# A hybrid attention and pooling layer: two PSUM banks for the attention output, with the transposes moved to the bank of the norm sums

## The chip, the cores and the metric

One Trainium2 chip, all 8 of its cores. Each core computes an eighth of the tokens and writes its own outputs; no core waits for another. The metric is the device time of the slowest core in microseconds (us). Engines are called by the names of the profile: PE (TensorE; PEld are its weight loads), DVE (VectorE), ACT (ScalarE), POOL (GpSimd) and SP (SyncE, which only issues transfers here).

## The reference

One layer of a decoder, with a prompt of 16,384 tokens (2,048 a core) and 128 samples of one token each (16 a core):

```
h = RMSNorm(x);  z = h @ w_in                 # 1024 -> 2304 columns
z = [q 8x64 | k 2x64 | v 2x64 | gate_attn 512 | u 512 | gate_pool 512]
A: attention over the last 128 keys and the own block, per-head RMS norm of q and k,
   a sink per head in the softmax's denominator, blocks of 128 queries
B: trailing means of u over 2/4/8/16 positions minus u, a 128x128 map per group, a scale
y = x + concat(A * silu(gate_attn), B * silu(gate_pool)) @ w_out
```

Beside y the last keys, values and u rows of the prompt are returned, and for the samples the caches shifted by one. The samples attend over their own cached 128 keys and values.

## The kernel before

**Tiles and phases.** A core's 2,048 tokens are four tiles of 512, ahead of them a halo of 128 tokens, of which only k, v and 16 columns of u are needed. For tile t, `B_steps` projects and `A_steps` attends. `B_steps` has three lists. G1: four `x_stage` calls (one for each 128 tokens), then k, v and the four q groups. G2: the attention gates. G3: u and the pool gates. `A_steps` has P1 (attention: 8 steps of scores and PV, and after every second one `attn_epi`), P2 (pooling) and P3 (output projection with residual). The program runs G of tile 0, then P1, P2, P3 of tile t merged with G1, G2, G3 of tile t+1. The samples' steps are appended to G3 of tile 3. For the last tile P2 comes first and the output blocks stand in P1.

**x_stage (L435 to L460).** Load 512 KB into one of three xb buffers, Square on ACT with a row sum (L444, its full-size output is thrown into the hn buffer), Ln and Exp for the row's scale (L446, L448), normalization on DVE into one of two hn buffers (L450), eight transposes on PE into one bank (L454), and a copy to hT (L457). hT has two large slots, one for every second tile.

**A projection group** is eight matmuls of 128x512 into bank B0 or B1 in turn (L467). q and k then take `_qk_norm`: Square on ACT (L478), a block-ones matmul into B2 (L479), Ln and Exp on ACT (L481, L483), one multiply on DVE (L485). sq, lnb and B2 are single. v is transposed through B2 (L515) and copied to Vall (L519). Gates are a SiLU on ACT (L544, L549), u a copy (L535). SiLU belongs to another activation table than Ln and Exp.

**Attention.** For a block of 128 queries and half of its heads: scores into B4 and B5 (L559), exp on ACT (L566) into one of four PT buffers, masks on DVE (L577; L570 and L573 in the first block), then in `attn_pv` denominators into B7 (L588) and PV products into B6 (L596). After both halves `attn_epi` adds the sink (L604, reads B7), takes 1/x by Ln and Exp on ACT (L607, L608), multiplies B6 into oT (L609) and gates oT on POOL (L611). rden and oT are single, and kTn and Vall are each one resource for all tiles. Output blocks go to (B6, B7) and (B4, B5) in turn, in the last tile to (B0, B1) and (B2, B3) (L663), and DVE adds the residual xr (L675, two buffers); pooling's small matmul uses B4 and B5, in the last tile B2 and B3 (L649).

**Order.** `S.add` records an operation with the names that it reads and writes and a modelled cost. `_deps` makes dependencies in program order: a write waits for the last writer and all readers of that name since. A PSUM bank is one name. `_list_schedule` then orders everything: in simulated time it takes next the operation that could start first, with a modelled extra of 1.4 us where ACT would have to change its table and 0.1 where PE changes its mode. Every engine runs its own list in that fixed order, and waits on semaphores. A changed dependency can thus change the order of all engines.

## Time and profile before

| | |
|---|---|
| median of 2 runs | 380.22 us (379.57 to 380.86) |
| the profiled execution | 380.38 us, span 378.4 us (core 0, the slowest; cores 373.9 to 378.4) |
| mean granted clock of PE on core 0 | 0.894 |
| PE busy | 300.7 us, 79% of the span |
| ACT, DVE, POOL busy | 165.8, 163.1, 81.3 us |
| HBM | 37.38 MB read, 11.21 MB written |

The span runs from the first to the last instruction. PE is the busiest engine, but matmuls are pipelined and their ends are modelled, so 79% is not 79% of its peak; a stage must be read from its own waits. "issue" in the chain of waits is time in which an engine waited for nothing that the profile shows. The granted clock is 1.00 at 2.4 GHz and 0.50 at 1.2 GHz.

### The profile page before, as it was taken

Reading aid. Unit: us, or ns where it says so; the run is one execution under the profiler, and the core shown is the slowest. Engines: PE = TensorE matmul, PEld = TensorE weight load, DVE = VectorE, ACT = ScalarE, POOL = GpSimd, SP = SyncE. Lnnn points to the kernel's source line nnn. Section 1 sums busy time; section 2 is a strip of 40 time slices with the busy share of each in tenths; the row PEclk is TensorE's granted clock in tenths of the full one; section 3 lists DMA queues with packets and bytes.
Section 4 is the critical chain, followed back from the end, with each engine's and each line's share of the span. In section 5 each row is a group of like instructions: output and inputs, shape, how many; then the busy total and the mean of one; then the engine's idle time right before and its main releaser. Section 6 shows DMA issues by size and latency. Waiting matters only on the chain.

```text
span 378.4 us, 5873 instructions; the slowest of 8 cores (373.9 to 378.4 us)
## 1 busy us (share of the span) xinstructions
PE 300.7 (79%) x1839; PEld 146.1 (39%) x1865; DVE 163.1 (43%) x276; ACT 165.8 (44%) x332; POOL 81.3 (21%) x84
## 2 busy tenths in 40 slices
PE   0136768899687899985878999986789999868993
PEld 0035333333343344443434344433333444645341
DVE  1405356210587723017756422226572215718842
ACT  1515268523978522244455621165654224663110
POOL 8000002240013346000113613001162400104510
PEclk9999696999959999997666999997899999855899
DMA  7999998980030002997460024330000304300235
GB/s 181 279 232 154 232 164 210 176 152 1 2 118 2 2 3 17 187 228 123 68 256 1 3 75 149 111 121 5 0 3 0 95 18 175 112 7 2 59 106 235
DMA packets 23404, 38.43 MB, mean 102 GB/s; under 512 B 5951, under 2 KB 15455, under 8 KB 23327
## 3 DMA queue, kind: packets, MB, share of 16 engines
q1 hardware_dynamic: 8207, 30.06, 25.5%
q0 software_dynamic: 15168, 8.00, 18.6%
q8 instruction: 16, 0.26, 0.3%
q14 instruction: 13, 0.11, 0.1%
HBM read 37.38 MB, written 11.21 MB: 128 GB/s over the span
## 4 chain that ended last, share of the span: by engine, by line
PE 54%; ACT 13%; DVE 11%; issue 11%; DMA 8%; POOL 2%; DVEq 0%; ACTq 0%; SPq 0%; POOLq 0%
PE B L467 31%; PE B L663 11%; DMA win<-w_in 7%; PE B L588 3%; ACT PT L566 3%; DVE PT L577 2%; ACT lnb L481 2%; PE B L559 2%; ACT lnb L483 2%; DVE rden L604 2%; PE B L596 2%; PE B L454 2%; DMA xr<-xh 2%; DVE qTn L485 2%; DVE ysb L675 1%
## 5 line engine op out<-in xcount | busy, mean ns | idle before, releaser
L467 PE MATMUL B<-hT,win 128*128 128x512 bf16 (+2 forms) x749 | 178.1, 351 | 23.6 <-DMA win<-w_in 10.4
L467 PEld LDWEIGHTS B<-hT,win 128*128 128x128 bf16 x768 | 68.8, 104 | 102.8 <-issue 51.6
L663 PE MATMUL B<-wout,mixT 128*128 128x512 bf16 x251 | 75.7, 379 | 1.6 <-DVE oT L609 1.0
L611 POOL TENSOR_TENSOR mixT<-oT,sga 128x512 bf16<-128x512 f32 x16 | 21.9, 1370 | 166.5 <-DVE oT L609 153.2
L675 DVE TENSOR_TENSOR ysb<-B,xr 128x512 f32<-128x512 f32 (+1 forms) x34 | 23.1, 687 | 49.5 <-PE B L663 34.8
L566 ACT ACTIVATE PT<-B 128x512 bf16<-128x512 f32 x64 | 35.7, 596 | 18.6 <-PE B L559 13.7
L577 DVE TENSOR_TENSOR PT<-PT,cstb 128x512 bf16<-128x512 bf16 x60 | 32.5, 560 | 23.6 <-ACT PT L566 22.5
L454 PE MATMUL B<-cstb,hn 128*128 128x128 bf16 (+1 forms) x144 | 21.7, 250 | 21.8 <-DVE hn L450 14.9
L663 PEld LDWEIGHTS B<-wout,mixT 128*128 128x128 bf16 x256 | 24.5, 97 | 30.9 <-issue 4.8
L450 DVE SCALAR_TENSOR_TENSOR hn<-xb,st,nwb_s 128x1024 bf16<-128x1024 f32 (+1 forms) x18 | 23.0, 1281 | 20.0 <-ACT st L448 20.0
L457 DVE COPY hT<-B 128x1024 bf16<-128x1024 bf16 (+1 forms) x18 | 11.9, 660 | 45.4 <-PE B L467 23.0
L559 PE MATMUL B<-qTn,kTn 64*128 64x256 bf16 x128 | 21.0, 319 | 12.6 <-ACT PT L566 9.3
L588 PE MATMUL B<-PT,onesb 128*64 128x256 bf16 x128 | 25.7, 331 | 5.1 <-DVE PT L577 3.9
L626 POOL TENSOR_TENSOR pta<-uT 128x527 f32<-128x527 f32 x16 | 17.0, 1065 | 48.3 <-ACT uT L535 35.4
L596 PE MATMUL B<-PT,Vall 128*64 128x128 bf16 x256 | 27.0, 258 | 0.3 <-DVE oT L609 0.2
L444 ACT ACTIVATE hn<-xb 128x1024 bf16<-128x1024 f32 (+1 forms) x18 | 19.0, 1057 | 16.8 <-PE B L454 7.3
L549 ACT ACTIVATE sgp<-B 128x512 f32<-128x512 f32 x16 | 9.6, 597 | 33.6 <-PE B L467 33.6
L478 ACT ACTIVATE sq<-B 128x512 bf16<-128x512 f32 (+1 forms) x21 | 12.3, 585 | 26.0 <-PE B L467 25.9
L535 ACT ACTIVATE uT<-B 128x512 f32<-128x512 f32 x16 | 9.6, 597 | 31.6 <-PE B L467 29.2
L454 PEld LDWEIGHTS B<-cstb,hn 128*128 128x128 bf16 (+1 forms) x144 | 12.8, 112 | 26.0 <-issue 24.4
L596 PEld LDWEIGHTS B<-PT,Vall 128*64 128x64 bf16 x256 | 20.3, 133 | 3.3 <-issue 3.0
L626 POOL TENSOR_TENSOR ptb<-pta 128x525 f32<-128x525 f32 (+1 forms) x16 | 17.9, 1116 | 11.7 <-DVE dT L633 10.3
(109 smaller groups left out, 270.7 us busy)
## 6 DMA issues: line engine op xcount, KB each, us to landing
xb<-xh SPq DMA_DIRECT2D x17, 512.0 KB, 7.8
xr<-xh SPq DMA_DIRECT2D x16, 512.0 KB, 5.7
y<-ysb SPq DMA_DIRECT2D x16, 512.0 KB, 3.3
win<-w_in POOLq DMA_DIRECT2D x9, 512.0 KB, 35.9
wout<-w_out POOLq DMA_DIRECT2D x8, 256.0 KB, 11.1
nks<-ck SPq DMA_DIRECT2D x1, 1016.0 KB, 16.5
nvs<-cv SPq DMA_DIRECT2D x1, 1016.0 KB, 10.9
nwb_s<-nwb SPq DMA_DIRECT2D x1, 512.0 KB, 5.9
```

The costliest lines, as they stand in the source:

```text
L450: S.add("dve", lambda e: e.scalar_tensor_tensor(out=H[0:rows, :], in0=X[0:rows, :], scalar=ST[0:rows, 2:3], in1=nwb[0:rows, :], op0=ALU.mu ...
L454: S.add("pe", lambda e, k=k: e.transpose(B3h[:, k * 128:k * 128 + rows], H[0:rows, k * 128:(k + 1) * 128], identb[0:rows, 0:rows]), r=[rh, ...
L467: S.add("pe", lambda e, k=k, b_=b_: e.matmul(B[b_][:, 0:T], win[:, k, j * 128:(j + 1) * 128], hT[hT_slot][:, k, 0:T], start=(k == 0), stop ...
L559: S.add("pe", lambda e, hp=hp, sb_=sb_, pc=pc, kc=kc, h=h: e.matmul(sb_[:, pc * 256:(pc + 1) * 256].rearrange("p (c q) -> p c q", c=2), kT ...
L566: S.add("act", lambda e, sb_=sb_, pt=pt: e.activation(out=pt[:].rearrange("p a c q -> p (a c q)"), in_=sb_[:], func=AF.Exp, scale=0.125), ...
L577: S.add("dve", lambda e, pt=pt: e.tensor_tensor(out=pt[:], in0=pt[:], in1=mask_pc.unsqueeze(2).to_broadcast([128, 2, 2, 128]), op=ALU.mult ...
L588: S.add("pe", lambda e, hp=hp, pt=pt, pc=pc, h=h: e.matmul(B[7][hp, cp * 256:(cp + 1) * 256].rearrange("p (c q) -> p c q", c=2), onesb[:, ...
L596: S.add("pe", lambda e, hp=hp, pt=pt, pc=pc, ci=ci, c=c, vb=vb, h=h: e.matmul(B[6][hp, c * 128:(c + 1) * 128], Vall[:, vb, 64 * h:64 * h + ...
L611: S.add("pool", lambda e: e.tensor_tensor(out=mixT[:, 0:4, q0:q0 + 128], in0=oT[:].rearrange("p (c q) -> p c q", c=4), in1=sga[:, :, q0:q0 ...
L626: S.add("pool", lambda e, dst=dst, src=src, lo2=lo2, sh=sh: e.tensor_tensor(out=dst[:, lo2:16 + T], in0=src[:, lo2:16 + T], in1=src[:, lo2 ...
L663: S.add("pe", lambda e, nh=nh, m=m, bk=bk: e.matmul(B[bk][0:rows, :], mx[:, m, col0:col0 + rows], wout[:, m, nh * 512:(nh + 1) * 512], sta ...
L675: S.add("dve", lambda e, nh=nh, bk=bk: e.tensor_tensor(out=Y[0:rows, nh * 512:(nh + 1) * 512], in0=B[bk][0:rows, :], in1=XR[0:rows, nh * 5 ...
```

## The change

The transposes of `x_stage` and of the samples' key cache, and the copies that read them, move from B3 to B2 (the name `B3h` stays, the bank under it changes). B3 becomes a second output bank for PV: in all tiles but the last, odd blocks of 128 queries write and read B3 and even ones B6. The samples' PV moves from B3 to B0. No operation is added or removed.

```diff
-        B3h = B[3][:].bitcast(BF16)
+        B3h = B[2][:].bitcast(BF16)
...
             for k in range(8):
                 S.add("pe", lambda e, k=k: e.transpose(B3h[:, k * 128:k * 128 + rows],
                                                        H[0:rows, k * 128:(k + 1) * 128], identb[0:rows, 0:rows]),
-                      r=[rh, "cstb"], w=["B3"], c=0.1)
+                      r=[rh, "cstb"], w=["B2"], c=0.1)
             S.add("dve", lambda e: e.tensor_copy(
                 out=hT[hT_slot][:, :, col0:col0 + rows],
                 in_=B3h[:].rearrange("p (k t) -> p k t", k=8)[:, :, 0:rows]),
-                r=["B3"], w=[f"hT{hT_slot}"], c=0.7)
+                r=["B2"], w=[f"hT{hT_slot}"], c=0.7)
...
-        def attn_pv(bi, cp, vblk):
+        def attn_pv(bi, cp, vblk, ob=6):
...
-                            B[6][hp, c * 128:(c + 1) * 128], Vall[:, vb, 64 * h:64 * h + 64], pt[:, pc, ci, :],
+                            B[ob][hp, c * 128:(c + 1) * 128], Vall[:, vb, 64 * h:64 * h + 64], pt[:, pc, ci, :],
                             start=(pc == 0), stop=(pc == 1), tile_position=(0, 64 * h)),
-                            r=[rpt, "Vall"], w=["B6"], c=0.06, pm=2)
+                            r=[rpt, "Vall"], w=[f"B{ob}"], c=0.06, pm=2)
-        def attn_epi(bi):
+        def attn_epi(bi, ob=6):
...
-            S.add("dve", lambda e: e.tensor_tensor(out=oT[:], in0=B[6][:], in1=rden[:], op=ALU.mult),
-                  r=["B6", "rden"], w=["oT"], c=0.65)
+            S.add("dve", lambda e: e.tensor_tensor(out=oT[:], in0=B[ob][:], in1=rden[:], op=ALU.mult),
+                  r=[f"B{ob}", "rden"], w=["oT"], c=0.65)
...
+            def obank(bi):
+                return 6 if (last or bi % 2 == 0) else 3
...
-                return lambda: attn_pv(bi, cp, 1 + ti * 4 + bi)
+                return lambda: attn_pv(bi, cp, 1 + ti * 4 + bi, obank(bi))
...
-                    P1.append(lambda bi=sc[s][0]: attn_epi(bi))
+                    P1.append(lambda bi=sc[s][0]: attn_epi(bi, obank(bi)))
```

In the samples' steps the key-cache transposes (L821) and their copy (L823) get the name B2, and the samples' PV matmuls (L903, L908) and the multiply that reads them (L919) get B[0] and the name B0.

## Rows read from the trace of the kernel before

**Rows 1.** The page's chain of waits, shares of the span by engine.
```profile
PE 54%; ACT 13%; DVE 11%; issue 11%; DMA 8%; POOL 2%; DVEq 0%; ACTq 0%; SPq 0%; POOLq 0%
```

**Rows 2.** Five stretches: length, busy us of PE, PEld, DVE, ACT, POOL, clock, DMA.
```profile
46.10:69.30 23.20, 16.96 (x89) 7.78 (x90) 11.98 (x15) 17.70 (x37) 5.02 (x9) 0.85 1.03 193
...
92.70:131.20 38.50, 31.07 (x220) 15.45 (x222) 26.78 (x46) 28.70 (x58) 8.04 (x6) 0.87 0.10 30
131.20:165.60 34.40, 34.17 (x154) 15.04 (x158) 7.04 (x14) 8.27 (x13) 11.21 (x11) 1.00 0.58 102
165.60:214.70 49.10, 38.91 (x245) 19.47 (x247) 29.60 (x47) 27.15 (x50) 11.20 (x11) 0.76 0.41 99
...
247.70:286.10 38.40, 29.87 (x198) 13.93 (x200) 21.80 (x37) 23.22 (x41) 11.26 (x11) 0.91 0.07 19
```

**Rows 3.** Line 596, what PE's idle time ahead of it ended with.
```profile
  DVE oT L609: 0.2, 1
```

**Rows 4.** Order of time, one block change in tile 2: start, us, instruction.
```profile
258.79 0.60 PE L588 MATMUL B<-PT,onesb 128*64 128x256 bf16 x4
...
259.64 0.68 DVE L609 TENSOR_TENSOR oT<-B,rden 128x512 f32<-128x512 f32 x1
...
260.46 0.27 PE L596 MATMUL B<-PT,Vall 128*64 128x128 bf16 x2
...
261.77 0.60 ACT L566 ACTIVATE PT<-B 128x512 bf16<-128x512 f32 x1 [1.93 <-PE B L596]
```

**Rows 5.** Order of time, 160 to 192 us: tile 2's k projection beside tile 1's attention.
```profile
165.62 0.60 ACT L478 ACTIVATE sq<-B 128x512 bf16<-128x512 f32 x1 [0.27 <-PE B L467]
...
169.69 1.06 ACT L444 ACTIVATE hn<-xb 128x1024 bf16<-128x1024 f32 x1
...
171.62 1.28 DVE L450 SCALAR_TENSOR_TENSOR hn<-xb,st,nwb_s 128x1024 bf16<-128x1024 f32 x1 [2.61 <-ACT st L448]
...
172.83 0.68 DVE L675 TENSOR_TENSOR ysb<-B,xr 128x512 f32<-128x512 f32 x1
...
176.64 0.58 PE L559 MATMUL B<-qTn,kTn 64*128 64x256 bf16 x2 [1.77 <-DVE ysb L675]
...
177.34 1.01 PE L821 MATMUL B<-cstb,ckb 128*128 128x128 bf16 x8
...
188.18 0.74 DVE L485 SCALAR_TENSOR_TENSOR kTn<-B,cstf,lnb 128x512 bf16<-128x512 f32 x1
```

**Rows 6.** Order of time, the same place one tile later (tile 3, tile 2's attention).
```profile
249.39 0.39 PE L559 MATMUL B<-qTn,kTn 64*128 64x256 bf16 x4
...
258.97 0.75 DVE L485 SCALAR_TENSOR_TENSOR kTn<-B,cstf,lnb 128x512 bf16<-128x512 f32 x1
```

**Rows 7.** Transfers issued from 155 to 157 us: count, KB, us to landing.
```profile
xr<-xh SPq DMA_DIRECT2D x1, 512.0 KB, 15.7
```

**Rows 8.** Chain of waits in order of time, 92 to 112 us.
```profile
102.50 1.29 DVE hn L450
...
103.92 1.01 PE B L454 x8
```

**Rows 9.** ACT in order of time, tile 0's q norms and first gate.
```profile
53.07 1.06 ACT L444 ACTIVATE hn<-xb 128x1024 bf16<-128x1024 f32 x1 [2.95 <-PE B L454]
...
54.12 0.58 ACT L478 ACTIVATE sq<-B 128x512 bf16<-128x512 f32 x1
...
66.75 0.69 ACT L481 ACTIVATE lnb<-B,cstf 128x512 f32<-128x512 f32 x1 [0.27 <-PE B L479]
...
69.56 0.60 ACT L544 ACTIVATE sga<-B 128x512 f32<-128x512 f32 x1
```

**Rows 10.** PE in order of time: ten projection matmuls, then eight transposes.
```profile
155.65 2.32 PE L467 MATMUL B<-hT,win 128*128 128x512 bf16 x10
...
174.26 0.61 PE L454 MATMUL B<-cstb,hn 128*128 128x128 bf16 x8 [2.08 <-DVE hT L457]
```

**Rows 11.** DVE in order of time at the start: tile 0's first block, the halo's V.
```profile
28.34 0.69 DVE L457 COPY hT<-B 128x1024 bf16<-128x1024 bf16 x1 [10.44 <-PE B L454]
...
29.20 0.28 DVE L519 CAST Vall<-B 128x128 bf16<-128x128 f32 x1
```

More of the change, by code:

```diff
@@ L821, in f @@
                 add("pe", lambda e, b=b, i=i: e.transpose(B3h[:, i * 128:(i + 1) * 128], ckb[:, b, :], identb),
-                    r=["ckb", "cstb"], w=["B3"], c=0.08)
+                    r=["ckb", "cstb"], w=["B2"], c=0.08)
             add("dve", lambda e: e.tensor_copy(out=KT[:, q8 * 8:(q8 + 1) * 8, :],
                                                in_=B3h[:].rearrange("p (b j) -> p b j", b=8)),
-                r=["B3"], w=["KT"], c=0.7)
+                r=["B2"], w=["KT"], c=0.7)
         return f
@@ L903, in f @@
             add("pe", lambda e: e.matmul(
-                B[3][hp, 0:64].rearrange("p (b c) -> p b c", b=N), vsb[:, 64 * h:64 * h + 64],
+                B[0][hp, 0:64].rearrange("p (b c) -> p b c", b=N), vsb[:, 64 * h:64 * h + 64],
                 pnb[:, h].rearrange("p c b -> p b c"), start=True, stop=False, tile_position=(0, 64 * h),
-                skip_group_check=True), r=[f"pnb{h}", "vsb"], w=["B3"])
+                skip_group_check=True), r=[f"pnb{h}", "vsb"], w=["B0"])
             for b in range(N):
                 add("pe", lambda e, b=b: e.matmul(
-                    B[3][hp, b * 4:(b + 1) * 4], cvb[:, b, 64 * h:64 * h + 64], PTs[:, h, b, :],
+                    B[0][hp, b * 4:(b + 1) * 4], cvb[:, b, 64 * h:64 * h + 64], PTs[:, h, b, :],
                     start=False, stop=(b == N - 1), tile_position=(0, 64 * h), skip_group_check=True),
-                    r=[f"PTs{h}", "cvb"], w=["B3"])
+                    r=[f"PTs{h}", "cvb"], w=["B0"])
         return f
@@ L918, in s_epi @@
         add("dve", lambda e: e.reciprocal(out=rdens[:], in_=rdens[:]), r=["rdens"], w=["rdens"], c=0.5)
-        add("dve", lambda e: e.tensor_tensor(out=oTs[:], in0=B[3][:, 0:64].rearrange("p (b c) -> p b c", b=N),
-                                             in1=rdens[:], op=ALU.mult), r=["B3", "rdens"], w=["oTs"])
+        add("dve", lambda e: e.tensor_tensor(out=oTs[:], in0=B[0][:, 0:64].rearrange("p (b c) -> p b c", b=N),
+                                             in1=rdens[:], op=ALU.mult), r=["B0", "rdens"], w=["oTs"])
         add("dve", lambda e: e.tensor_tensor(out=mixTs[:, 0:4, 0:N], in0=oTs[:].rearrange("p b c -> p c b"),
```

## The prediction

> **What bounds the kernel now.** I read the chain of waits first, by engine. TensorE has little over half of it; ScalarE, VectorE and unexplained issue time have a good third together [rows 1]. So the kernel is neither bound by TensorE throughout nor by one other engine, and I cut the span into stages with the table of stretches [rows 2]. The reader is to see two kinds. From 131.2 to 165.6 us (gates and pooling inputs of tile 1 beside tile 0's output projection) TensorE is busy 34.17 of 34.40 us at full clock: whatever is added there is paid in full. In the stages that hold attention or the q and k norms, TensorE is idle a fifth of the time or more: 6.2 of 23.2, 7.4 of 38.5, 10.2 of 49.1 and 8.5 of 38.4 us. There the time is the length of a chain over PE, ACT and DVE. The change touches both kinds.
>
> **The intended edit, a second PV bank.** Before it, the next block's PV matmuls may not write B6 until L609 has read it. By the list of releasers TensorE was idle for that only 0.2 us in all [rows 3], but that counts only stalls where nothing else stood in the queue. The order of time in tile 2 shows more [rows 4]: the denominators (L588) run from 258.79 to 259.39, L609 ends at 260.32, L596 starts at 260.46, and the exponential at 261.77 then waits 1.93 us for L596 to release its PT buffer. With a bank of its own L596 could start at 259.39, 1.07 us sooner. There are nine such block changes in tiles 0 to 2 (three each; the last tile stays on B6). In three of the nine L596 starts within 0.15 us of L609's end, as here; in the others something else comes later. Bounds: 0 (the denominator bank B7, rden and oT stay single) and 9 x 1.07 = 9.6 us. I take two thirds of the three tight ones, **-2 us**: B7 still has to be read by L604 first.
>
> The Trainium skill (Perfetto Trace Analysis, Matmuls) says that independent matmul groups should rotate through different banks so that an evacuation overlaps the next group. Row and rule agree for PV, but the same sentence speaks against B2, where transposes and norm now take turns; by it alone, with -2 for PV, the added terms below and no gain from the transposes that leave, the sum would be 380.4 - 2 + 9.3 = 387.7.
>
> **The larger edit: transposes on B2.** B2 is also the bank of the q/k norm sums (L479, read by L481) and of the V transposes (L515, read by L519). The planner keeps program order per bank name. So block transposes (L454) of tile t+1 may no longer run before the last q norm of tile t has been read. Before the change they did: tile 3's first three blocks after the hoisted one, the sample block and the key cache went through the stage of 165.6 to 214.7 us. They move behind q, into the stages where TensorE is full. What they leave:
>
> *Stage of 165.6 to 214.7.* The k projection is squared at 165.62, but the first scores start only at 176.64, released by the evacuation L675 of the previous output block; L675 stood in VectorE's queue among the x blocks' L450 and L457 (Square at 169.69, L450 at 171.62, waiting 2.61 us for its statistics) [rows 5]. In tile 2's stage, with no x block in it, the first scores come at 249.39, 1.7 us after the stage opens, and kTn is written at 258.97, 11.3 us in, against 188.18, 22.6 us in [rows 5, 6]. Not all of the 11.0 us can go: the residual xr issued between 155 and 157 us lands 15.7 us later [rows 7], about 171.5, and two evacuations of 0.68 [rows 5] and some 0.1 of issue put the scores at 173.0 at the earliest: -3.6. The key-cache transposes leave two groups of 1.01 on the same chain [rows 5]: -2.0. Together **-5.6**; bounds 0 (DVE's new order holds L675 back as long) and -10.7 (the stage becomes as long as tile 2's 38.4).
>
> *Stage of 92.7 to 131.2.* One L450 (1.29) and its eight transposes (1.01) lie on the chain [rows 8]: **-2.3**; bounds 0 and -5.
>
> *Stage of 46.1 to 69.3.* Five Squares of 1.06 us run on ScalarE between the q norms. The one shown lets its tile's own Square for q (L478) start only at 54.12 [rows 9]. Not each of the five stands in the way of a norm; I take two thirds of their 5.3: **-3.5**; bounds 0 and -5.3.
>
> What they cost where they arrive:
>
> *Transposes in full stages.* Eight back to back take 0.61 us, so (0.61 - 0.22)/7 = 0.056 apart [rows 10], where a projection matmul takes (2.32 - 0.38)/9 = 0.216 [rows 10]. Tiles 1 to 3 bring 96, the key cache 16: 112 x 0.056 = **+6.3**. The sample's eight are 16 columns wide and go at nothing; if they stall, they stall by less than one such block, 0.6. Bounds 0 (they fall into holes that the gates leave, below) and 12 (at half clock, where eight take 1.01 [rows 8]).
>
> *Start.* Tile 0's first block is transposed before 28.34 while w_in lands; now it must wait for the halo's V copy, 29.20 to 29.48 [rows 11], and takes up to 1.01 more [rows 8]: copy at 30.6 instead of 28.34. Upper bound +2.3, lower 0 (hidden under weights); I take **+1.5**, because the next blocks need its hn buffer.
>
> *The first gate.* The last q norm's L481 starts at 66.75 and the first gate's SiLU at 69.56, 2.8 us [rows 9]. Only two hn buffers exist, so blocks 2 and 3 of the next tile have their Square, and their Ln and Exp, after the transposes of blocks 0 and 1, right where the gates begin. One such block takes 171.62 - 169.69 = 1.93 us [rows 5]; two are 3.9. TensorE may run two gate groups ahead (banks B0 and B1), 16 x 0.216 = 3.5. What is left is 0.4 a stage; **+1.5** for three, bounds 0 and 12.9 (below). Queued behind on SP are the xb loads of these blocks, which wait for L450 and now stand between xr loads and y stores; the stores' slack (two ysb buffers) hides it, else about 2 us.
>
> *Free:* the sample's PV on B0 instead of B3 waits for nothing but exponentials it already needs; the sample's pooling on B0 then waits for one small oTs, hidden behind the last tile's attention.
>
> Sum: -2 - 5.6 - 2.3 - 3.5 + 6.3 + 1.5 + 1.5 = -4.1. The profiled execution took 380.38 us (378.4 in the span), 0.16 above the median 380.22. 380.38 - 4.1 = 376.3, said as **376**.
>
> **The rivals.** *Gates behind x blocks (slower).* Place: ScalarE between the last q norm and the first gate, in tiles 1, 2 and 3's x stages. If the planner puts four blocks there (two of this tile, two of the next, whose hn buffers have just come free), 4 x 1.93 = 7.7 us pass, 4.2 to 4.3 more than TensorE's two groups cover: 12.9 in three stages instead of 1.5. The 3.5 of the q stage are then only carried over. 376.3 + 11.4 + 3.5 = 391. It decides from three blocks on (5.8 us against 3.5 of cover). For it: the order goes by earliest modelled start and a change of table counts there. Against: in two of three stages output matmuls can fill the hole.
>
> The Trainium skill (Perfetto Trace Analysis, Optimization Strategy) says that where the most-contended engine changes between regimes, interleaving the regimes may help. This change takes filler out of latency-bound stages, so by that rule the time comes out on this rival's side; the idle 10.2 us of the stage that had the most filler [rows 2] speak against it here.
>
> *The stages collapse (faster).* The stage of 165.6 falls to tile 2's 38.4 us (-10.7 instead of -5.6) and half the PV bound is won (-5 instead of -2): 376.3 - 5.1 - 3 = 368. For it: tile 2's stage shows that length without x blocks. Against: xr's landing.
>
> *The second bank does nothing.* B7, rden and oT are still single, so the PV chain runs as before and only the transposes move: 376.3 + 2 = 378; if VectorE's order holds the stage of 165.6 as well, 378.3 + 5.6 = 384. For it: 0.2 us in [rows 3].
>
> **How the numbers follow.** Every instruction order is planned anew, so the terms are uncertain in both directions. Forecast 0.38, bank does nothing 0.25, collapse 0.24, gates behind x blocks 0.13. The likeliest gives 376. The range 366 to 387 holds the first three with the bounds of the unknown terms, and reaches halfway to the fourth. 2% is about what a measurement of this kernel tells from no change: under 372.6 is faster, 0.24; over 387.8 slower, 0.13; between them 0.63.
>
> **What would show it.** In the changed trace: no L454 of tiles 2 and 3 between the first k Square and the last q norm of a tile; the stage that begins with tile 2's k Square 4 to 7 us shorter than 49.1; L596 of odd blocks starting before the previous L609 ends; the gate stages 1.8 us longer each, with the transposes between projection matmuls; tile 0's first block copied (L457) after the halo's V copy, not before it. I am wrong if ScalarE shows four Squares between the last L481 and the first SiLU, with TensorE idle and its granted clock down from 1.00 there; or if the attention stages keep their length without the x blocks, which would say that norm and softmax set it, not the transposes.

## The result, and the profile after

The changed kernel takes **423.8 us** (median of 11 runs, 418.5 to 428.8) against 379.9 us (median of 10 runs of the kernel before beside them); the prediction of 376 us (366 to 387) was wrong in size and sign. Four of the 11 and one of the 10 are executions in a slower state that strikes any kernel now and then, so that ratios, and from here on medians and differences, are of the others: 421.6 against 379.8 us, which is 41.7 more, a ratio of 1.110 (interval 1.106 to 1.115). The profiled execution took 424.5 us, its slowest core (core 1) 422.8 us of span; the cores lie between 404.9 and 422.8 us, where before they lay between 373.9 and 378.4.

The page's chain of waits of the changed kernel, shares of the span by engine, against [rows 1]:

```profile
PE 46%; DMA 19%; ACT 13%; issue 9%; DVE 9%; POOL 2%; SPq 1%; ACTq 0%; DVEq 0%; POOLq 0%
```

No work was added, yet transfers go from 8% to 19% of the chain. Where the time went is read best from one event per tile, the first SiLU of its attention gates (in the order of time of ACT), and the end of the span:

| kernel | tile 0 | tile 1 | tile 2 | tile 3 | end |
|---|---|---|---|---|---|
| before | 69.6 | 132.3 | 215.9 | 287.4 | 378.4 |
| changed | 86.7 | 139.8 | 237.0 | 319.7 | 422.8 |
| later by | 17.1 | 7.5 | 21.1 | 32.3 | 44.4 |

So 17.1 us are lost ahead of tile 0's gates, 9.6 of them come back, and then each of the last three pieces loses 11 to 14 us. The table of stretches of the changed kernel (columns as in [rows 2]) shows the stages that answer to those of before:

```profile
45.20:86.70 41.50, 27.02 (x160) 12.42 (x161) 18.15 (x32) 23.55 (x46) 5.03 (x9) 0.78 0.94 157
114.00:139.80 25.80, 20.10 (x126) 8.66 (x125) 14.83 (x24) 16.97 (x29) 7.94 (x8) 1.00 0.00 1
139.80:173.00 33.20, 32.23 (x156) 14.35 (x154) 5.94 (x11) 8.16 (x15) 8.20 (x8) 1.00 0.58 113
173.00:199.00 26.00, 8.73 (x38) 3.93 (x38) 8.01 (x11) 6.76 (x18) 0.00 (x0) 0.72 0.78 166
199.00:237.00 38.00, 32.03 (x196) 15.58 (x194) 21.07 (x36) 22.70 (x42) 11.40 (x11) 0.79 0.14 51
285.20:319.70 34.50, 27.55 (x185) 12.90 (x184) 19.15 (x33) 18.14 (x31) 10.55 (x10) 1.00 0.02 5
```

The dense stage of gates (third line) kept its length (33.2 us; 34.4 in [rows 2]). New is the fourth: 26 us in which TensorE works 8.73, between the last gate of tile 1 and the first k Square of tile 2. Before, those two stood 0.9 us apart (k Square at 165.62, [rows 5]; last gate 164.75). One tile later it is 17.0 us (268.20 to 285.20) against 1.4.

**What fills the hole.** ACT of the kernel before, order of time (start, us, instruction): the Squares of x blocks that run beside tile 0's attention.

```profile
100.86 1.08 ACT L444 ACTIVATE hn<-xb 128x1024 bf16<-128x1024 f32 x1
...
110.56 1.06 ACT L444 ACTIVATE hn<-xb 128x1024 bf16<-128x1024 f32 x1 [1.63 <-PE B L454]
```

And ACT of the changed kernel, all Squares of x blocks from 72 to 198 us, with the last gate (L549) and the next k Square (L478):

```profile
72.94 1.06 ACT L444 ACTIVATE hn<-xb 128x1024 bf16<-128x1024 f32 x1 [0.88 <-DVE PT L573]
...
79.90 1.06 ACT L444 ACTIVATE hn<-xb 128x1024 bf16<-128x1024 f32 x1 [3.27 <-DMA xb<-xh]
...
171.41 1.06 ACT L444 ACTIVATE hn<-xb 128x1024 bf16<-128x1024 f32 x1 [3.46 <-PE B L454]
...
172.46 0.58 ACT L549 ACTIVATE sgp<-B 128x512 f32<-128x512 f32 x1
172.94 1.05 ACT L444 ACTIVATE hn<-xb 128x1024 bf16<-128x1024 f32 x1
...
178.74 1.06 ACT L444 ACTIVATE hn<-xb 128x1024 bf16<-128x1024 f32 x1 [2.57 <-DVE hn L450]
...
196.94 1.06 ACT L444 ACTIVATE hn<-xb 128x1024 bf16<-128x1024 f32 x1 [16.36 <-DMA xb<-xh]
...
198.96 0.58 ACT L478 ACTIVATE sq<-B 128x512 bf16<-128x512 f32 x1
```

Between 79.9 and 171.4 us no x block is squared: both hn buffers are full and wait to be transposed. PE of the changed kernel, the transposes of tile 2's blocks (the first line is the first of eight, the next two the last two of them) and then k's matmuls:

```profile
137.38 0.22 PE L454 MATMUL B<-cstb,hn 128*128 128x128 bf16 x1
...
145.09 0.22 PE L454 MATMUL B<-cstb,hn 128*128 128x128 bf16 x1
...
170.76 0.22 PE L454 MATMUL B<-cstb,hn 128*128 128x128 bf16 x1
...
171.92 0.61 PE L454 MATMUL B<-cstb,hn 128*128 128x128 bf16 x8 [0.30 <-DVE hT L457]
177.52 1.01 PE L454 MATMUL B<-cstb,hn 128*128 128x128 bf16 x8 [4.99 <-DVE hn L450]
179.91 1.01 PE L454 MATMUL B<-cstb,hn 128*128 128x128 bf16 x8 [1.38 <-DVE hT L457]
...
183.49 5.63 PE L467 MATMUL B<-hT,win 128*128 128x512 bf16 x16
```

On B2 they come after tile 1's last q norm (its Square is at 134.48). At that moment the dense stage begins, and every operation of it stands earlier in the program. The planner takes what could start first and, at equal start, what stands first in the program; with TensorE full everything ready starts equally, so seven transposes find a gap by 145 and the eighth waits for the end of the stage. The other three blocks of tile 2 come behind it, two of them with their Squares and norms, so that k's matmuls start at 183.49, last line. And k's Square at 198.96 stands on ACT behind a block of tile 3, whose Square at 196.94 waited 16.36 us for its load.

**Rows that answer to the other groups of before.** What PE's idle time ahead of line 596 ended with, changed kernel (against [rows 3]; this one wait is at 374.5 us, in the last tile, which keeps one bank), and one block change of tile 1 in order of time (against [rows 4]):

```profile
  DVE oT L609: 1.0, 1
```

```profile
208.01 0.38 PE L588 MATMUL B<-PT,onesb 128*64 128x256 bf16 x2 [0.18 <-DVE rden L604]
...
209.70 0.69 DVE L609 TENSOR_TENSOR oT<-B,rden 128x512 f32<-128x512 f32 x1
...
209.75 0.27 PE L588 MATMUL B<-PT,onesb 128*64 128x256 bf16 x1 [0.15 <-DVE PT L577]
...
209.86 0.22 PE L596 MATMUL B<-PT,Vall 128*64 128x128 bf16 x1
```

The PV product now starts 0.5 us before L609 ends at 210.39, as the change means it to. What it waited for in its place is the mask L577 and, first of all, the denominator bank: L588 at 208.01 is released by L604.

ACT of the changed kernel from tile 0's last q norm to its gates (against [rows 9]), and DVE at the start (against [rows 11]):

```profile
64.07 0.69 ACT L481 ACTIVATE lnb<-B,cstf 128x512 f32<-128x512 f32 x1 [0.67 <-PE B L479]
...
85.39 1.28 ACT L544 ACT_TABLE_LOAD   x1
86.68 1.29 ACT L544 ACTIVATE sga<-B 128x512 f32<-128x512 f32 x2
```

```profile
28.09 0.29 DVE L519 CAST Vall<-B 128x128 bf16<-128x128 f32 x1 [3.02 <-PE B L515]
30.23 0.69 DVE L457 COPY hT<-B 128x1024 bf16<-128x1024 bf16 x1 [1.84 <-PE B L454]
```

Between the last Ln of the q norms and the first SiLU lie 22.6 us and not 2.8: four x blocks, and with them ten exponentials of tile 0's attention, which all use the table that is loaded. This is the sign by which the prediction said it would be wrong, four Squares there with TensorE idle and its granted clock down (0.73, and PE busy 13.59 of 21.90 us). It came in one stage of the four:

```profile
64.80:86.70 21.90, 13.59 (x116) 7.66 (x117) 14.50 (x26) 14.44 (x31) 0.26 (x1) 0.73 0.92 179
```

### The profile page after: what moved, and what is told of

Its sections match the earlier page's. It is cut to its first block, busy times and chain, and to the rows that moved or that the text cites. A ratio compares the mean times of both kernels' runs of the same rounds, so it can differ in the third digit from the quotient of the medians.

```text
span 422.8 us, 5913 instructions; the slowest of 8 cores (404.9 to 422.8 us)
## 1 busy us (share of the span) xinstructions
PE 310.2 (73%) x1865; PEld 146.9 (35%) x1865; DVE 161.4 (38%) x276; ACT 172.2 (41%) x336; POOL 80.2 (19%) x84
## 4 chain that ended last, share of the span: by engine, by line
PE 46%; DMA 19%; ACT 13%; issue 9%; DVE 9%; POOL 2%; SPq 1%; ACTq 0%; DVEq 0%; POOLq 0%
PE B L467 25%; PE B L663 10%; DMA xb<-xh 6%; DMA win<-w_in 6%; DMA cvb<-cv 6%; PE B L588 2%; PE B L559 2%; ACT PT L566 2%; ACT lnb L481 2%; PE B L596 2%; DMA xr<-xh 1%; DVE PT L577 1%; ACT lnb L483 1%; DVE qTn L485 1%; ACT hn L444 1%
## 5 line engine op out<-in xcount | busy, mean ns | idle before, releaser
L467 PE MATMUL B<-hT,win 128*128 128x512 bf16 (+2 forms) x768 | 182.2, 357 | 25.7 <-DMA win<-w_in 11.2
L467 PEld LDWEIGHTS B<-hT,win 128*128 128x128 bf16 x768 | 67.9, 105 | 110.6 <-issue 62.5
L663 PE MATMUL B<-wout,mixT 128*128 128x512 bf16 x256 | 77.2, 379 | 1.2 <-DVE oT L609 0.5
L611 POOL TENSOR_TENSOR mixT<-oT,sga 128x512 bf16<-128x512 f32 x16 | 20.8, 1302 | 213.4 <-DVE oT L609 150.9
L577 DVE TENSOR_TENSOR PT<-PT,cstb 128x512 bf16<-128x512 bf16 x60 | 29.4, 503 | 36.0 <-ACT PT L566 34.3
L675 DVE TENSOR_TENSOR ysb<-B,xr 128x512 f32<-128x512 f32 (+1 forms) x34 | 23.0, 688 | 49.1 <-PE B L663 43.2
L559 PE MATMUL B<-qTn,kTn 64*128 64x256 bf16 x128 | 22.1, 330 | 26.3 <-ACT PT L566 22.5
L454 PE MATMUL B<-cstb,hn 128*128 128x128 bf16 (+1 forms) x144 | 19.3, 251 | 25.7 <-DVE hn L450 17.6
L588 PE MATMUL B<-PT,onesb 128*64 128x256 bf16 x128 | 24.2, 350 | 6.2 <-DVE PT L577 3.8
L596 PE MATMUL B<-PT,Vall 128*64 128x128 bf16 x256 | 27.1, 270 | 1.0 <-DVE oT L609 1.0
L478 ACT ACTIVATE sq<-B 128x512 bf16<-128x512 f32 (+1 forms) x21 | 12.3, 585 | 30.2 <-PE B L467 30.2
L596 PEld LDWEIGHTS B<-PT,Vall 128*64 128x64 bf16 x256 | 21.3, 139 | 2.7 <-issue 2.1
L549 ACT ACTIVATE sgp<-B 128x512 f32<-128x512 f32 x16 | 9.6, 597 | 28.2 <-PE B L467 27.7
L609 DVE TENSOR_TENSOR oT<-B,rden 128x512 f32<-128x512 f32 x16 | 11.0, 689 | 24.3 <-POOL mixT L611 11.0
L457 DVE COPY hT<-B 128x1024 bf16<-128x1024 bf16 (+1 forms) x18 | 11.9, 660 | 21.8 <-PE B L454 21.7
## 6 DMA issues: line engine op xcount, KB each, us to landing
win<-w_in POOLq DMA_DIRECT2D x9, 512.0 KB, 34.4
```

The lines of the kernel that those rows point to most:

```text
L454: S.add("pe", lambda e, k=k: e.transpose(B3h[:, k * 128:k * 128 + rows], H[0:rows, k * 128:(k + 1) * 128], identb[0:rows, 0:rows]), r=[rh, ...
L467: S.add("pe", lambda e, k=k, b_=b_: e.matmul(B[b_][:, 0:T], win[:, k, j * 128:(j + 1) * 128], hT[hT_slot][:, k, 0:T], start=(k == 0), stop ...
L559: S.add("pe", lambda e, hp=hp, sb_=sb_, pc=pc, kc=kc, h=h: e.matmul(sb_[:, pc * 256:(pc + 1) * 256].rearrange("p (c q) -> p c q", c=2), kT ...
L577: S.add("dve", lambda e, pt=pt: e.tensor_tensor(out=pt[:], in0=pt[:], in1=mask_pc.unsqueeze(2).to_broadcast([128, 2, 2, 128]), op=ALU.mult ...
L588: S.add("pe", lambda e, hp=hp, pt=pt, pc=pc, h=h: e.matmul(B[7][hp, cp * 256:(cp + 1) * 256].rearrange("p (c q) -> p c q", c=2), onesb[:, ...
L596: S.add("pe", lambda e, hp=hp, pt=pt, pc=pc, ci=ci, c=c, vb=vb, h=h: e.matmul(B[ob][hp, c * 128:(c + 1) * 128], Vall[:, vb, 64 * h:64 * h ...
```

## The experiments

Medians in us, as said above; the ratio is to the kernel before, run beside each, with its 95% interval.

| run | in a few words | median | ratio |
|---|---|---|---|
| changed | | 421.6 | 1.110 (1.106 to 1.115) |
| e1 | transposes on B2, one PV bank | 397.0 | 1.044 (1.041 to 1.047) |
| e2 | second PV bank, transposes stay on B3 | 385.7 | 1.015 (1.012 to 1.018) |
| e3 | changed, sample copies late | 410.3 | 1.080 (1.077 to 1.083) |
| e4 | changed, sample's transposes on B3 | 414.2 | 1.090 (1.086 to 1.093) |
| e5 | before's banks and waits in e1's order | 396.5 | 1.043 (1.040 to 1.046) |
| e6 | changed, next x blocks between the norms | 400.1 | 1.053 (1.048 to 1.058) |
| e7 | changed, B2 rid of norm sums | 393.3 | 1.034 (1.030 to 1.037) |
| e8 | e7 with one PV bank | 381.5 | 1.003 (0.999 to 1.007) |
| e9 | e8's order, two PV banks in the run | 384.2 | 1.010 (1.008 to 1.013) |
| e10 | changed, table change priced at 0.3 | 403.0 | 1.059 (1.055 to 1.063) |
| e11 | e2 with repairs | 387.3 | 1.018 (1.016 to 1.020) |
| e12 | changed with all repairs | 396.0 | 1.041 (1.038 to 1.044) |
| e13 | e7, sample's output on B3 | 391.7 | 1.028 (1.023 to 1.033) |
| e14 | e7, sample's SiLUs unpriced | 396.0 | 1.040 (1.036 to 1.044) |
| e15 | e3, sample's SiLUs unpriced | 419.5 | 1.102 (1.096 to 1.109) |
| e16 | e12 with other table prices | 400.4 | 1.052 (1.047 to 1.058) |
| e17 | e13, gates amid the exponentials | 390.1 | 1.025 (1.021 to 1.029) |
| e18 | e3, gates amid the exponentials | 415.5 | 1.090 (1.085 to 1.096) |

**Each half alone.** e1 has the lines of the change's diff for `x_stage` and the key cache and no others; e2 has the rest. The first line below is e1's, the last e2's.

```diff
-        B3h = B[3][:].bitcast(BF16)
+        B3h = B[2][:].bitcast(BF16)
...
+                return 6 if (last or bi % 2 == 0) else 3
```

> The first kernel with one half of the change: the x and cache transposes move from B3 to B2, all attention output stays on B6 and the sample's on B3. Theory 1 (the shared bank: transposes and norm sums of one tile now follow each other in program order, and the order of the whole program changes with it): at least half of the 44 us, 400 to 415 us. Theory 2 (the second output bank does the harm, by sharing B3 or by the order that it allows): 376 to 384 us.

> The other half: odd attention blocks of tiles 0 to 2 write B3, sample output B0, and the transposes stay on B3, so that they share with the odd blocks and not with the norm sums. Theory 1 as it was put (B2 is what costs): 376 to 386 us. A wider form of it (any bank shared between the transposes and the work that is merged with them costs): 390 to 405 us. Theory 2 (the second output bank does the harm): 405 to 425 us.

e1 came out at 397.0, under the 400 to 415 of theory 1: 16.4 us over the kernel before beside it, two fifths of the loss and not half. e2 lost 5.1 and gained nothing; 385.7 is the upper edge of theory 1 as it was put. Theory 2 fits neither. The halves add up to 21.5 of 41.7 us; the rest appears only when both are there. The hole ahead of k is in e1 as well (172.88 to 186.55 and 254.59 to 271.46 us), about half of it in e2 (163.97 to 171.66, 244.51 to 250.85), where odd PV blocks and transposes take turns on B3: the wider form of theory 1 has the right mechanism there and too high a price.

**Order or waits.** In e5 the planner is given the name B2 for the transposes as well, but the banks and the semaphores are before's. All engines have e1's sequence. With plan=True the extra names count, and the second call, on the order that came out, leaves them away.

```diff
-                      r=[rh, "cstb"], w=["B3"], c=0.1)
+                      r=[rh, "cstb"], w=["B3"], c=0.1, pw=["B2"])
...
-        self._deps()
+        self._deps(plan=True)
...
             order = self._list_schedule()
...
+            self._deps()
```

> The first kernel's banks and its semaphore waits (transposes on B3, attention output on B6), but issued in exactly the order of e1_transposes_only on every engine: the planner is told that the transposes share B2, the semaphores are derived from the true banks. If what costs in e1 is the order that the sharing made the planner write: 392 to 399 us, as e1 (397.0). If it is the waits for B2 during the run, which are gone here: 380 to 387 us.

396.5 against 397.0: the waits for the shared bank cost nothing while the program runs. All of e1's loss is in the order that was written when the kernel was built. The order of the changed kernel itself was not run with the first kernel's waits, so for it the same is likely and not shown.

**Where the x blocks stand.** e6 keeps the changed kernel's banks and moves the four `x_stage` calls of the next tile between this tile's steps, so that program order on B2 lets them run early.

```diff
-            for bi in range(4):
-                G1.append(lambda bi=bi: x_stage(xh[128 + t0 + bi * 128:128 + t0 + (bi + 1) * 128, :], 128, hs_, bi * 128))
...
+            own = [lambda: proj_k(hs_, TT, 128 + t0, last), lambda: proj_v(hs_, TT, 1 + ti * 4, last)]
+            own += [lambda c=c: proj_q(c, hs_, TT, qs) for c in range(4)]
+            nxt = [] if last else [X(ti + 1, bi) for bi in range(4)]
+            for w in "xoxoxoxooo":
+                src = own if w == "o" else nxt
+                if src:
+                    G1.append(src.pop(0))
```

> The changed kernel, all on its shared banks, with the program written so that the four x blocks of the next tile stand between this tile's k, V and q steps instead of behind them; the work is the same. If the loss comes from the x blocks being pushed behind the norms of the tile before (and their loads behind the cvb wait on SP): 390 to 403 us, Square's wait of 16.4 us for xb gone, and tile 0's first SiLU before 80 us (86.7 in the changed kernel). If sharing the banks costs by itself, and only the cvb wait goes: 408 to 414 us.

400.1: 21.5 us less than the changed kernel, inside the first reading. ACT of e6, order of time:

```profile
107.11 1.06 ACT L444 ACTIVATE hn<-xb 128x1024 bf16<-128x1024 f32 x1 [0.18 <-PE B L454]
...
174.60 0.60 ACT L549 ACTIVATE sgp<-B 128x512 f32<-128x512 f32 x1 [3.99 <-PE B L467]
176.46 0.60 ACT L478 ACTIVATE sq<-B 128x512 bf16<-128x512 f32 x1 [1.26 <-PE B L467]
```

The x blocks run beside the attention again and the hole of 26.5 us is 1.9. The first SiLU is at 78.0. All x loads are issued by 132 us, ahead of the copies (from 158), so that this gain holds that of e3 below.

**The copies on SP.** e3 takes the four transfers of the sample step (nps and spf like the two shown) out of the way.

```diff
-        add("sp", lambda e: e.dma_start(out=nks_d[:, 0:127, :], in_=ck[:, 1:128, :]), r=["ckb"], dma="nks_c")
-        add("sp", lambda e: e.dma_start(out=nvs_d[:, 0:127, :], in_=cv[:, 1:128, :]), r=["cvb"], dma="nvs_c")
...
+        add("sp", lambda e: e.dma_start(out=nks_d[:, 0:127, :], in_=ck[:, 1:128, :]), r=["KT"], dma="nks_c")
+        add("sp", lambda e: e.dma_start(out=nvs_d[:, 0:127, :], in_=cv[:, 1:128, :]), r=["KT"], dma="nvs_c")
...
-    steps.append(s_copies)
...
     steps.append(s_kt(1))
+    steps.append(s_copies)
```

> The changed kernel with the four transfers of the sample step (cache copies and pool state) given behind the cache transposes and waiting for them instead of for the loads of ckb and cvb, so that no x load stands behind a wait for cvb in SP's order. Theory 3 (the x loads that wait behind them are the cause of the 28 us with 10.3 us of TensorE work at 172 to 200 us): 13 to 17 us less, 407 to 411 us, and the wait of 16.4 us of Square for xb gone. Theory 1 alone (the late x loads only show that the x blocks are late anyway): 419 to 425 us.

11.3 us less (14.0 between the two profiled executions), a little under theory 3's 13 to 17, and only partly by its reason. SP of the changed kernel, order of time of issues:

```profile
179.15 0.51 SPq L813 DMA_DIRECT2D nvs<-cv  x1
179.71 0.57 SPq L814 DMA_DIRECT2D nps<-sp  x1
180.34 0.62 SPq L815 DMA_DIRECT2D spf<-sp  x1
181.19 2.14 SPq L443 DMA_DIRECT2D xb<-xh  x2
```

In e3 the same two loads are issued at 178.53, 2.7 us sooner, since they wait for an xb slot in any case. What differs is how long they take. Transfers issued from 178 to 186 us: count, KB, median us to landing, changed kernel, and then e3:

```profile
xb<-xh SPq DMA_DIRECT2D x3, 512.0 KB, 15.9
nvs<-cv SPq DMA_DIRECT2D x1, 1016.0 KB, 10.3
...
spf<-sp SPq DMA_DIRECT2D x1, 480.0 KB, 15.1
nps<-sp SPq DMA_DIRECT2D x1, 448.0 KB, 12.3
```

```profile
xb<-xh SPq DMA_DIRECT2D x3, 512.0 KB, 4.6
```

Behind 1.9 MB of such transfers a block lands in 15.9 us, without them in 4.6. These 11.3 us and the 2.7 on SP make 14.0, near the 14.2 by which the two slowest cores' spans differ (422.8 and 408.6). It holds for the slowest core only: over the executions the mean span of the eight cores falls by 6.5 us (413.8 to 407.3), and the rest of the gain is that they end together again. Before, the copies were issued at the same time (nvs at 175.67) and hurt no x block, because all x loads had been issued by 110 us. The Trainium skill (DMA: Bandwidth & Descriptors, Queues, rings and completion order) says that SP has one ring on each of the DMA engines, and that descriptors are consumed in ring order on each. The landings agree with it: nvs, nps and spf, issued in this order, land at about 189, 192 and 195 us, and the first x block behind them is squared at 196.94.

**The sample's transposes.** In e4 the key cache and the sample's x block go back to B3.

```diff
+            B3h, rB = (B3s, "B3") if rows == NSMP else (B2h, "B2")
```

> The changed kernel with the transposes of the sample (its x block and both cache groups) back on B3, those of the prompt tiles still on B2. If the 21 us that the stage behind the last dense stretch grew by come from the sample's steps standing in one line on B2: 402 to 410 us, with the last tile's scores starting 10 or more us earlier against the end of tile 2. If that stage is long because it starts late and with other work left over: 418 to 426 us.

7.4 us less, and at 414.2 between the two readings, which it does not tell apart.

**What the second bank is worth.** In e7, e8, e9, e13, e14 and e17 the norm-sum matmul is left out, so that B2 holds little but transposes. The last two lines are e9's alone, whose sample output is on B3 as in e8: the planner takes the odd blocks' bank for B6, as e5 does with B2.

```diff
-            S.add("pe", lambda e: e.matmul(B[2][:, 0:T], blkb, sq[:, 0:T], start=True, stop=True),
-                  r=[rsq, "cstb"], w=["B2"], c=CP(T))
-            S.add("act", lambda e: e.activation(out=lnb[:, 0:T], in_=B[2][:, 0:T], func=AF.Ln, scale=1.0 / 64,
-                                                bias=epsc), r=["B2", "cst"], w=[rln], c=CA(T), tbl=1)
+            S.add("act", lambda e: e.activation(out=lnb[:, 0:T], in_=sq[:, 0:T], func=AF.Ln, scale=1.0,
+                                                bias=epsc), r=[rsq, "cst"], w=[rln], c=CA(T), tbl=1)
...
-                            r=[rpt, "Vall"], w=[f"B{ob}"], c=0.06, pm=2)
+                            r=[rpt, "Vall"], w=[f"B{ob}"], c=0.06, pm=2, pw=["B6"])
```

> The changed kernel with the norm-sum matmul left out: the logarithm reads the squares from SBUF, so q and k are scaled by single elements and not by the sums of their heads. The transposes then share B2 with V's transposes only, and odd attention blocks have B3 to themselves in tiles 0 to 2. To be read against e8_bank_free_one. If a second output bank with few sharers is worth the 2 to 10 us of the prediction: 2 to 10 us less than e8. If the output bank was never what set the end: within 2 us of e8, or more than it by the x blocks that are still in one line with V.

> The control of e7_bank_free: e1_transposes_only with the norm-sum matmul left out in the same way, and all attention output on B6 as in the first kernel. If the sharing with the norm sums is what e1 lost its 16 us to: 370 to 382 us (21 sums of 0.3 to 0.5 us and their hops are gone as well, which is worth some 4 to 12 us). If it was lost to the sharing with V and the sample: 386 to 396 us.

> e8_bank_free_one (norm-sum matmul left out, as there) with the second output bank in the run alone: odd attention blocks of tiles 0 to 2 write B3 and the semaphores follow that, but the planner is told that they still share B6, so that every engine has exactly the order of e8. If the wait of the next block's output matmuls for the multiply that empties the bank costs what the prediction's first term says: 373 to 380 us (e8 382.2). If nothing is gained because the order already puts other work there: 381 to 384 us. The 11 us of e7 against e8 would then be the order that the second bank makes the planner write.

e8 stands at 381.5 (382.2 over all of its executions), with transposes on B2: 15.5 us under e1, at the upper edge of the first reading. How much of that is the missing sums themselves is not known, since no run has the first kernel's banks without them. With the second bank, e7 loses 11.8 us again. And e9, which has the second bank in the run and e8's order, gains nothing (384.2). What PE's idle time ahead of the PV matmuls ended with, and below it the exponentials that waited for these matmuls (us, times), in e8 and in e9:

```profile
  DVE oT L607: 1.3, 1
...
  ACT PT L564: 5.1, 4
```

```profile
  DVE oT L611: 1.4, 1
...
  ACT PT L568: 5.3, 4
```

PE has one wait each, behind 310 us, in the last tile, where e9 too has one bank: the nine block changes that the second bank is for hold PE up nowhere in e8. The wait of the exponentials that [rows 4] shows is as long with two banks. The Trainium skill's rule (Perfetto Trace Analysis, Matmuls) that independent matmul groups should rotate through banks has nothing to win here, by this pair: e9 less e8 is +2.7 us.

**Where the planned second bank loses.** e13 puts the sample's output on B3 again, e14 takes the price of a table change off the sample's SiLUs, e17 holds the last tile's exponentials of blocks 2 and 3 until those SiLUs are done. One line of each, in this order.

```diff
-                B[0][hp, b * 4:(b + 1) * 4], cvb[:, b, 64 * h:64 * h + 64], PTs[:, h, b, :],
+                B[3][hp, b * 4:(b + 1) * 4], cvb[:, b, 64 * h:64 * h + 64], PTs[:, h, b, :],
...
-            S.add("act", lambda e: e.activation(out=dst[:, c, 0:T], in_=bank[:, 0:T], func=AF.Silu), r=[rb], w=[rd], c=CA(T), tbl=2)
+            S.add("act", lambda e: e.activation(out=dst[:, c, 0:T], in_=bank[:, 0:T], func=AF.Silu), r=[rb], w=[rd], c=CA(T), tbl=2 if T > NSMP else 0)
...
-                    r=[f"B{4 + h}"], w=[rpt], c=0.55, tbl=1)
+                    r=[f"B{4 + h}"] + (["sgps"] if kcol >= 128 + 3 * TT + 2 * 128 else []), w=[rpt], c=0.55, tbl=1)
```

> e7_bank_free (norm-sum matmul left out) with the sample's output on B3 as in the first kernel, so that against e8_bank_free_one the odd blocks on B3 are the only difference. If the 11 us of e7 against e8 (393.3 to 382.2) come from the sample's output sharing B0 with projections, scores and its output block: 382 to 386 us. If they come from the order that the second bank lets the planner write, which puts all 16 exponentials of the last tile ahead of the sample's SiLUs: 390 to 395 us.

> e7_bank_free (norm-sum matmul left out) with one change in the planner: the eight SiLUs of the sample are planned without the price of a table change, so that they come among the last tile's exponentials instead of behind all 16 of them. If e7's 11 us are the sample's gates, and with them the pool groups and output blocks, being put off: 382 to 387 us, with the sample's first SiLU at 328 to 335 us (347.2 in e7). If the tail is long for another reason: 391 to 396 us.

> e13_bank_free_sample_B3 (391.7 us; norm-sum matmul left out) with the exponentials of the last tile's blocks 2 and 3 held until the sample's SiLUs are done, so that these stand as one group behind half of the exponentials, near where e8 has them, with 2 changes of table there and not the 10 of e14. If the sample's gates put off behind all 16 exponentials are e13's 9 us: 380 to 386 us, with the pool groups of the last tile starting before 350 us. If the order loses elsewhere (tiles 0 to 2): 388 to 394 us.

e13 stays at 391.7: B0 is not it. e13 and e8 differ by the odd blocks' bank alone and are 10.2 us apart; up to tile 3's first SiLU they are 1.8 apart (288.05, 286.29), so most is lost in the tail. ACT there, e8 and then e13: the last exponential ahead of the sample's SiLUs, the table load, the first SiLUs.

```profile
330.09 1.08 ACT L564 ACTIVATE PT<-B 128x512 bf16<-128x512 f32 x2 [0.77 <-PE B L557]
331.19 1.28 ACT L542 ACT_TABLE_LOAD   x1
332.49 0.46 ACT L542 ACTIVATE sgas<-B 128x16 f32<-128x16 f32 x2
```

```profile
346.41 0.60 ACT L564 ACTIVATE PT<-B 128x512 bf16<-128x512 f32 x1 [0.33 <-PE B L557]
347.02 1.28 ACT L542 ACT_TABLE_LOAD   x1
348.32 0.46 ACT L542 ACTIVATE sgas<-B 128x16 f32<-128x16 f32 x2
```

In e8 the SiLUs stand behind 9 of the 16 exponentials, in e13 behind all, 15.8 us later. e14 moved them but lost by it: from 330 to 351 us ACT is busy 20.25 of 21.00 us, with 11 table loads of 1.28 us, so e14 tells nothing of the place alone.

e17 does it with two loads; the first SiLU is at 336.04, and the first product of the last tile's pool groups (L649) at 346.7, as expected. The time, 390.1, is in the second reading and misses the first. Over the four executions of each the mean span of the eight cores falls from 387.3 us in e13 to 384.6 (e8: 376.6), so the late gates look like 3 of some 11 us; the slowest core, which sets the time, gains less than that. The rest of the 10.2 us is not explained.

**The same in the changed kernel.**

> The changed kernel on its own banks, with one number of the planner changed: a change of ScalarE's table is priced at 0.3 us instead of 1.4 us, so that the SiLU of the gates is not put off while exponentials are ready. The order that comes out also has all x loads ahead of the wait for cvb, so e3 (410.3 us) is what it stands against. If late gates (tile 0's at 86.7, the sample's at 375.7 us) are most of what is left: 393 to 403 us, in spite of 4 more changes of table at 1.28 us or so each. If not: 406 to 414 us.

> e3_copies_late (410.3 us) with the sample's SiLUs planned without the price of a table change. In e3, too, they stand behind all 16 exponentials of the last tile. If that holds back its tail as in e7: 398 to 404 us. If the shared B2, on which the sample's norms, sums and pool groups stand in line, holds it back anyway: 407 to 412 us.

> e3_copies_late (410.3 us) with the same: the exponentials of the last tile's blocks 2 and 3 held until the sample's SiLUs are done. If the sample's gates are what makes the tail of the changed kernel long: 398 to 404 us. If the sample's line on B2 is late whatever the gates do: 406 to 413 us.

e10 changes `TBL_SWITCH = 1.4` to `0.3` and is 7.3 us under e3, with tile 0's first SiLU at 67.8 us; 403.0 is the upper edge of the first reading. e15 (e3 with e14's edit) and e18 (e3 with e17's) leave tile 0 as it is and move only the sample's gates: 9.2 and 5.2 us slower than e3, above both readings of each. In the changed kernel an earlier place of the sample's gates gains nothing by either edit; why it loses is not shown.

**All repairs, and a version to win with.** e11 is e2 with the edits of e6 and e13; e12 is the changed kernel with those of e3, e6, e10 and e13; e16 has e14's in place of e10's.

> A try at the purpose of the change by another road: odd blocks on B3 as in the changed kernel, the transposes left on B3 with them (as e2), the sample's output on B3 again, and the next tile's x blocks written between this tile's k, V and q steps (as e6). If the order was all that e2 lost and a second bank is worth something: 372 to 379 us. If a second bank is worth nothing in this kernel: 380 to 388 us.

> The changed kernel's banks for transposes (B2) and odd blocks (B3) with all four repairs: x blocks between the norms (e6), sample copies late (e3), the sample's output on B3 again, table price 0.3 us (e10). If the whole loss is order and lines, and none of it the shared bank as such: 378 to 388 us. If what is left of e1's 16 us stays: 389 to 398 us.

> The changed kernel's banks with the repairs of e12, but the price of a table change left at 1.4 us for the prompt tiles and taken away for the sample's SiLUs alone (12 of the 23 table loads of e12 against the first kernel's 11 were in its last 110 us): x blocks between the norms, copies late, sample output on B3. If e12 lost to its table loads what was left: 380 to 388 us. If the transposes and norm sums on one bank still cost some 12 us whatever the order: 391 to 399 us.

e12 closes both holes (0.8 and 1.9 us) and still ends at 396.0, in its second reading: its tile 0 gates begin 4.1 us late (73.6) and end 11 late, and 7 more are lost behind tile 3's gates. e16, with the table price of the prompt tiles left as it was, is slower (400.4, above both readings). e11 closes e2's holes as well (1.6 and 1.9 us, where e2 has 7.7 and 6.3) and is no faster than e2: tile 1's first SiLU comes at 139.8 us and not at 131.5. A closed hole alone does not bring the time back. No version with a second PV bank came under the kernel before.

## Why the prediction was wrong

**Second PV bank, -2 (bounds 0 and -9.6).** Nothing in the run (e9), +5.1 as planned with the transposes in place (e2), +10.2 beside a nearly free B2 (e13 to e8). The reading of [rows 4] failed: L596 following L609 closely is not L596 delaying the end. [rows 3], 0.2 us, had it.

**Transposes leave: -5.6, -2.3, -3.5.** The premise held (no transposes of the next tile between a tile's first k Square and its last q norm), and the stages did get shorter. Tile 0's q norms take 1.8 us less (last Ln 2.7 us sooner, 64.07 and not 66.75; first k Square 0.9 sooner). The stages that begin with a k Square take 25.8, 38.0 and 34.5 us where [rows 2] has 38.5, 49.1 and 38.4, more than forecast; in the first of them tile 0's ten early exponentials are gone too, and the granted clock is 1.00 and not 0.87. But the x blocks went to a place ahead of these stages and not through the full ones: from the last gate to tile 2's first SiLU it is 64 us (173.0 to 237.0), where it was 50.6 (165.3 to 215.9).

**Transposes in full stages, +6.3 (bounds 0 and 12): the step that failed.** "They move behind q, into the stages where TensorE is full", the text says, and prices them as if they went through there. They are planned by program position, and the full stage stands ahead of them: one block of four goes through, its last transpose at the stage's end, and the other three come after it on the path to the next k. Undoing that position alone returned 21.5 of 41.7 us (e6), with what e3 returns among it.

**xb loads on SP, 0 to 2.** 11.3 us (e3), and by the transfers' time far more than by SP's queue. The text looked for what the loads queue behind among xr and y; the 1.9 MB of copies stood next to them.

**The first gate, +1.5 (bounds 0 and 12.9).** The first SiLU comes 17.1 us later. The rival named the place and the cause, x blocks on the loaded table, and priced 4.3 us a stage in three stages; it came in one, ahead of tile 0's gates, and cost more there. The text left out that attention's exponentials use the same table and follow through. In tile 0 a lower table price brings the SiLU back to 67.8 (e10).

**Start, +1.5:** L457 came 1.9 us later (30.23), and the k Square not at all (45.25, 46.16 before). **Sample's PV on B0, free:** right to 1.6 us (e13 to e7).

**The tail had no term.** From tile 3's last gate (ending at 310.6) to the end were 67.9 us before, and are 79.6 (from 343.2). In e4, with the sample's transposes on B3, they are 74.3 (338.7 to 413.0). The rest, and what keeps e12 15 us above the kernel before, stays open.

**The range** took every bound from one stage's rows and let the planner change each by itself. e1, e2 and the whole (16.4, 5.1 and 41.7) show that the pieces of an order do not add.

## What to carry to other kernels

Where a planner orders by program position, a shared buffer name does not only add waits: it decides what may run ahead, and an operation that loses its place ahead of a full stage comes behind it. Before sharing a bank, ask which run-ahead the old bank carried (here: a tile of x blocks, and with them all loads before a burst of copies). An order can be tested apart from its waits, as e5 and e9 do; it told here that the bank wait was worth nothing. And the planner can be asked before any run: the modelled end of its order (`sim_end`, L161) goes from 353.3 us in the kernel before to 372.2 in the changed one, 364.3 in e1 and 357.7 in e2. That has the sign of all three, though not the size, and it is no measurement: for e11 it is 351.9, where 387.3 us were measured against 380.9 for the kernel before.

## What the runs showed of the hardware

Eight cores run one program without waiting for each other, yet a burst of copies sets them apart. In the profiled executions their spans lie within 4.5 us before, within 17.9 in the changed kernel and 15.6 in e4, and within 2.4 in e3, where the copies are out of the way of the x loads (in the other executions 8.1 to 17.1 in the changed kernel, 2.3 to 6.4 in e3). What ACT's Square waited for, changed kernel, core 1 (the last to end) and core 5 (the first): us in total, times, longest.

```profile
ACT hn L444 <- DMA xb<-xh: 30.0, 6, 16.4
```

```profile
ACT hn L444 <- DMA xb<-xh: 11.7, 5, 5.6
```

The same three 512 KB loads, issued within 6 us of each other on both cores, take 15.9 us to land on core 1 and 10.8 on core 5 (medians); over the eight cores it is 9.0 to 16.1 us behind the copies, and 4.1 to 6.8 in e3. The metric takes the slowest.
